# Splitting the weights ahead of the z Silu in the heads stage of a two-block transformer kernel

## The diff under test

In `act_heads` the split of the next slab's high part (`act_hi`) is issued at the head of every step. For the q and k slab (j = 0) that is where it was. For the v and z slab (j = 1) it was issued behind the z Silu and is now issued ahead of it. The number and the order of the splits stay the same, and no other engine's program is changed.

```diff
--- before.py
+++ after.py
@@ -2299,8 +2299,8 @@
         if n == BA_AT:
             act_hi(k)
             act_decay(k, layer)
+        act_hi(k)
         if j == 0:
-            act_hi(k)
             s.wait_ge(*k.qk_convolved.at(hd + 1))
             s.activation(k.qa[:, hd, :], k.cy[:, 0, :], ACT.Silu)
             s.activation(k.ka[:, hd, :], k.cy[:, 1, :], ACT.Silu).then_inc(*k.qk_silued.up())
```

## The program it belongs to

```python
def hybrid_mixer(u, w_in, conv_w, a_log, dt_bias, dn_norm, w_a, w_b, w_o):
    B, S, _ = u.shape
    proj = u @ w_in
    ...
    qkv = jax.nn.silu(causal_depthwise_conv(dn_qkv, conv_w))      # 4 taps, 8 heads of 128
    q, k, v = jnp.split(qkv, 3, axis=-1)
    q = l2norm(q.reshape(B, S, DN_HEADS, DN_HEAD_DIM)) * (DN_HEAD_DIM ** -0.5)
    k = l2norm(k.reshape(B, S, DN_HEADS, DN_HEAD_DIM))
    ...
    g = -jnp.exp(a_log.astype(jnp.float32)) * jax.nn.softplus(
        dn_a.astype(jnp.float32) + dt_bias.astype(jnp.float32))
    o_a = gated_delta_rule(q, k, v, g, beta).astype(u.dtype)
    o_a = rmsnorm(o_a, dn_norm) * jax.nn.silu(dn_z.reshape(B, S, DN_HEADS, DN_HEAD_DIM))
    ...
```

## Where the time went without the edit

| | |
|---|---|
| median of three runs | 2887.08 us |
| the profiled execution, its own time | 2887.71 us |
| span of its profile | 2886.4 us |
| TensorE matmuls busy, whole span | 2738.2 us (95%) |
| VectorE busy | 1992.5 us (69%) |
| ScalarE busy | 1239.3 us (43%) |
| heads stage, first layer, 1548 to 1650 us: TensorE / VectorE / ScalarE busy | 101.78 / 88.36 / 53.56 us of 102.00 |
| heads stage, second layer, 2306 to 2410 us: the same | 103.67 / 89.00 / 54.42 us of 104.00 |
| granted TensorE clock in these two stretches, share of full speed | 0.97 / 0.95 |
| first layer: VectorE's waits around the decay arithmetic | 1.51 us (for the small slab), 4.76 us (for ScalarE) |
| first layer: split of the 16-column slab, behind the first head's z Silu | 0.30 us |
| first layer: TensorE's wait for ScalarE's last Square (L2310) before the last column sums | 0.2 us |

### Its profile

The page is one execution under the profiler, slowest core; times in us unless marked ns, Lnnn a source line. Parts: engine busy times, 40 slices in busy tenths (PEclk is TensorE's granted clock), DMA queues, the critical chain, the costliest instruction groups (busy, mean ns, idle before and its releaser), DMA issues.

```text
span 2886.4 us, 61219 instructions
## 1 busy us (share of the span) xinstructions
PE 2738.2 (95%) x26612; PEld 2596.3 (90%) x26612; DVE 1992.5 (69%) x2888; ACT 1239.3 (43%) x1634; POOL 335.9 (12%) x332
## 2 busy tenths in 40 slices
PE   7999998999999997998999989999999999989999
PEld 5888886999999777997999988989999998988998
DVE  4787685777876797787656965666565587647654
ACT  2222323545444334434545523455464454144643
POOL 5000001102001121003110020021020202000301
PEclk9999999999999998999999999999999999999999
DMA  8355354799996685998666622456676664243664
GB/s 292 118 183 163 115 168 121 209 277 280 285 279 202 198 244 171 289 320 223 187 174 166 177 61 88 117 162 190 172 205 176 180 169 124 75 118 118 174 173 136
DMA packets 747401, 525.17 MB, mean 182 GB/s; under 512 B 19370, under 2 KB 711788, under 8 KB 747004
## 3 DMA queue, kind: packets, MB, share of 16 engines
q1 hardware_dynamic: 741808, 515.87, 62.0%
q0 software_dynamic: 4128, 5.06, 0.6%
q10 hardware_dynamic: 1196, 0.32, 0.0%
HBM read 520.07 MB, written 2.94 MB: 181 GB/s over the span
## 4 chain that ended last, share of the span: by engine, by line
PE 43%; DVE 9%; ACT 4%; issue 4%; DMA 1%; POOL 0%; DVEq 0%; SPq 0%; ACTq 0%; POOLq 0%
PE bank L519 12%; PE bank L520 12%; PE bank L521 12%; DVE weights_lo L498 3%; ACT weights_hi L487 2%; DVE conv_out L2377 2%; PE bank L2551 1%; PE bank L2543 1%; PE bank L2555 1%; PE bank L1520 1%; PE bank L548 1%; ACT mac_gate L2107 0%; DMA side_weights<-in_ada_w 0%; DVE mac_prod L2162 0%; DVE conv_out L2374 0%
## 5 line engine op out<-in xcount | busy, mean ns | idle before, releaser
L498 DVE TENSOR_TENSOR weights_lo<-weights_raw,weights_hi 128x2048 fp32r<-128x2048 f32 (+3 forms) x414 | 853.1, 2061 | 218.6 <-ACT weights_hi L487 218.3
L487 ACT ACTIVATE weights_hi<-weights_raw 128x2048 fp32r<-128x2048 f32 (+3 forms) x414 | 711.6, 1719 | 629.3 <-PE bank L521 473.8
L519 PE MATMUL bank<-ffn_in_hi,weights_hi 128*128 128x256 f32 x1184 | 336.1, 284 | 11.9 <-DVE ffn_in_lo L1290 9.7
L520 PE MATMUL bank<-ffn_in_lo,weights_hi 128*128 128x256 f32 x1184 | 332.2, 281 | 0.0
L521 PE MATMUL bank<-ffn_in_hi,weights_lo 128*128 128x256 f32 x1184 | 332.0, 280 | 0.0
L519 PE MATMUL bank<-mac_in_hi,weights_hi 128*128 128x256 f32 x1024 | 284.0, 277 | 3.1 <-DVE mac_prod L2159 1.9
L519 PE MATMUL bank<-mix_in_hi,weights_hi 128*128 128x256 f32 x960 | 277.3, 289 | 6.6 <-DVE mix_in_lo L2058 3.7
L520 PE MATMUL bank<-mac_in_lo,weights_hi 128*128 128x256 f32 x1024 | 282.9, 276 | 0.0
L521 PE MATMUL bank<-mac_in_hi,weights_lo 128*128 128x256 f32 x1024 | 282.9, 276 | 0.0
L520 PE MATMUL bank<-mix_in_lo,weights_hi 128*128 128x256 f32 x960 | 269.6, 281 | 0.0
L521 PE MATMUL bank<-mix_in_hi,weights_lo 128*128 128x256 f32 x960 | 269.3, 280 | 0.0
(11 more groups left out here) (437 smaller groups left out, 6985.7 us busy)
## 6 DMA issues: line engine op xcount, KB each, us to landing
weights_raw<-in_ffn_w SPq DMA_DIRECT2D x132, 512.0 KB, 6.5
weights_raw<-in_w_in SPq DMA_DIRECT2D x120, 512.0 KB, 5.2
side_weights<-in_ada_w SPq DMA_DIRECT2D x86, 576.0 KB, 4.7
weights_raw<-in_ffn_wg SPq DMA_DIRECT2D x88, 512.0 KB, 4.0
weights_raw<-in_ffn_wu SPq DMA_DIRECT2D x88, 512.0 KB, 5.4
weights_raw<-in_ffn_wd SPq DMA_DIRECT2D x64, 704.0 KB, 4.7
weights_raw<-in_ffn_w SPq DMA_DIRECT2D x48, 704.0 KB, 7.4
side_weights<-in_ada_w SPq DMA_DIRECT2D x112, 256.0 KB, 3.1
```

Source lines behind the costliest of these rows:

```text
L487: k.s.activation(k.w_hi[i % HIGHS][:, 0:n], k.raw[s % RING][:, 0:n], ACT.Copy).then_inc(*k.hi.up())
L498: k.v.tensor_tensor(k.w_lo[s % RING][:, 0:n], k.raw[s % RING][:, 0:n], k.w_hi[i % HIGHS][:, 0:n].bitcast(F32), ALU.subtract).then_inc(*k.l ...
L519: k.te.matmul(out, l[0], r[0], start=first, stop=False)
L520: k.te.matmul(out, l[0], r[1], start=False, stop=False)
```

## Measured

Run time went up by 0.76%.

Six timed runs of the changed kernel took 2908.86 to 2915.86 us, median 2912.11; the kernel before beside it 2887.39 us. The ratio is 1.0076, 95% interval 1.0058 to 1.0092, so the change costs 17 to 27 us. The ratio is an estimate over the runs and not the quotient of the two medians, which is 1.0086. In the second chip job (see the last experiment) the ratio was 1.0067 (1.0043 to 1.0090), 12 to 26 us. The profiled execution took 2906.46 us, three more executions of the same kernel 2905.94 to 2911.07 us.

The account below looks back on a forecast made before the run. The heads stage looks matmul-bound, but the prediction took its end to be set by VectorE's chain: 5 x 1.5 = 7.5 us a layer, 15 us over two layers, from 2887 to 2902 us, range 2897 to 2906.

Parts of the forecast that it names:

- the path: Heads stage: the split delays the z Silu, VectorE's bank copy waits for it, and TensorE's last column sums come later.
- The sum: Whole kernel: five heads at 1.5 us make 7.5 us in a layer, 15 us in two layers, giving 2902 us.
- The stall per head: VectorE ahead of the bank copy: the Silu ends near 1593.4, giving 1.5 us of new idle time in each head.
- Which heads count: Heads stage: only the third to the seventh lie on the chain, 7.5 us; first, second and eighth cost nothing.
- The end of the stage: TensorE's last column sums, first layer: they move from 1645.85 to about 1653.3, 7.5 us in each layer.
- What follows is matmuls in order, which move with them: TensorE behind the last column sums: matmuls in order move with the sums; no further loss counted there.
- The strongest way to the other side: Heads stage: TensorE, busy 101.78 of 102 us, has finished slabs enough to absorb VectorE's delay; 2887 us, chance of same 0.06.

Follow-up runs that it names:

- the second chip job: Job that served all four follow-up experiments, with 22 runs of the kernel before; the changed kernel in it took median 2903.93 us, ratio 1.0067.
- the last experiment: The changed kernel without any edit, profiled and timed again on the chip of the other three experiments, against the kernel before: median 2903.93 us, ratio 1.0067.

## Review

### Why the prediction was wrong

The forecast was 2902 us within 2897 to 2906; measured were 2912.1 us in the first job (ratio 1.0076) and 2903.9 us in the second (1.0067). The direction and the path were right. The sum missed one term, the half clock of TensorE behind a new idle time, 4 us in both layers. With it the forecast would have been 2906 us, the upper end of its range; the 6 us from there to the median of the first job are in no trace of the changed stage, and the range was too narrow for what this kernel scatters by. That the median of the second job, of four runs, lies in the range is the luck of that scatter, since the missing term was there too.

**Main cause of the outcome.** The weight split ahead of the z Silu delays that Silu by its own length, VectorE's copy of the v bank waits for the Silu, and from the third head on VectorE had no pause in which to take the delay up. With VectorE's wait taken away and the split left where the change put it, the kernel took 0.9999 of the time before (0.9986 to 1.0013). The loss of 12 to 27 us runs through that one wait.

**The stall per head: right.** Forecast was 1.5 us of new idle time on VectorE in each head; the changed kernel shows 1.57 us before the copy and 12.40 us from head to head instead of 10.90.

**Which heads count: right, as far as the runs resolve it.** The forecast counted the third to the seventh head, five of eight. With the split moved in the first, second and eighth head alone the kernel took 1.0004 of the time before (0.9991 to 1.0017), although VectorE idled 2.33 us in the second head and 2.52 us in the eighth. The trace of the changed kernel agrees. In the first layer the third head's v copy comes 1.5 us later behind the first q copy (41.80 us against 40.33), which is one stall, although the second head had stalled too; from there to the last column sums it takes another 6.0 us more (59.79 against 53.83), which is four. In the second layer it is 0.9 and 5.9 us. The reordering of just the five was not run by itself.

**The end of the stage, 7.5 us later in each layer: nearly right.** The last column sums (TensorE adds up the squares of the last head's q and k, which closes the chain through the heads) came 7.1 us later, measured from the first q copy (101.64 against 94.53 us, means of both layers); in the first layer 7.4. The step rested on a wait of TensorE of 0.2 us, which told that VectorE's chain, not the 101.78 us of busy matmuls, set the moment of the sums. It was a close call: in the kernel before, TensorE needs 11.45 us for a head (the rows below) and VectorE 10.90, so VectorE, which came late out of the decay arithmetic, was catching up by 0.55 us a head and was only just the later of the two at the end. Column sums of the kernel before, third, fourth and fifth head:

```profile
1593.74 0.31 PE L543 MATMUL bank<-ident_ones,squares 128*32 128x1 f32 x16
...
1605.19 0.31 PE L543 MATMUL bank<-ident_ones,squares 128*32 128x1 f32 x16
...
1616.64 0.31 PE L543 MATMUL bank<-ident_ones,squares 128*32 128x1 f32 x16
```

**"What follows is matmuls in order, which move with them": the step that failed.** The forecast let the work behind the last column sums follow at its old pace and so put that part at nothing. It moved, and became slower. When VectorE's chain falls behind, TensorE runs out of slabs and idles 4.0 us ahead of the last sums (3.8 in the second layer). Behind that idle time the granted clock is at half, the 1.2 GHz level, until 3.6 to 6.3 us behind the start of the sums, and from the sums to the first transposes it takes 7.5 to 8.8 us instead of 5.9. That is 2.1 us in a layer over the four layers profiled (mean 8.0), 4 us in all. With 30 matmuls in the idle time, and VectorE's stalls left in place, the clock stayed full, the 5.93 us came back in both layers and the ratio was 1.0052 (1.0034 to 1.0069), 15.0 us, about what the forecast had. The idle time could have been read ahead. An estimate from the trace before: VectorE at 12.40 us a head holds up a TensorE that needs 11.45 by 0.95 us a head at most, 3.8 us over the four steps from the third head's sums to the seventh's, so that at least 3.7 of the 7.5 us had to open as one idle time ahead of the last sums. The changed kernel shows 3.1 us of waits between slabs in the first layer, and the 4.0 us. The Trainium skill, TensorE: Matmul & The Clock Gate, Part 1, says that TensorE's clock is 1.2 GHz unless recent activity releases it to 2.4 GHz; by that rule, the trace agrees, with 1.00 ahead of the idle time and 0.50 behind it. The Trainium skill says in the same part that the moment at which activity brings the full clock back varies from run to run; the spread from 3.6 to 6.3 us, and with it that from 7.49 to 8.81 us, fits that. In one place of the same stage the measurement goes another way than that rule, and it decides: in the kernel before the granted clock was at half from 1572 to 1579 us, although TensorE had been busy in all of the 8 us ahead.

**The strongest way to the other side: rightly held unlikely.** It was that TensorE's lead would take up the delays. TensorE kept its own pace of 11.45 us only from the third head's sums to the fourth's (to the fifth's in the second layer), then it was held up too; and VectorE, the later of the two at the last sums, brought its whole delay there.

**The sum.** 7.1 and 2.1 us are 9.2 us in a layer, 18.4 us in both, against 19.3 us (12.4 to 26.0) and 21.9 us (16.7 to 26.6) from the two ratios. Measured straight from the first q copy to the scores, both layers together lost 18.1 us in one profile of the changed kernel and 18.8 us in the other, while their spans were 18.8 and 24.1 us above that of the kernel before. The 24.7 us between the medians of the first job hold more than the change: its own times of before spread from 2885.5 to 2899.9 us, and those of the second job from 2877.5 to 2892.9 in 22 runs. One source of the scatter is in the traces: in stretches of tens of microseconds the same back-to-back matmuls of 128x256 start every 113 ns or every 118 ns at a granted clock of 1.00. In one profile of the changed kernel the slow pace filled 1960 to 2120 us, in another profile of the same kernel it did not. What sets that pace was not tried and stays open. A range of 9 us took no account of it.

### What to carry to other kernels

Ahead of an operation that frees a shared resource (here a Silu that releases a bank pair to another engine), put nothing that is not urgent: both operations waited for the same slab, and the split had slack while the Silu had none. Where two engines are both nearly full in a stage, compare what each needs for one step of the pipeline (here 11.45 us and 10.90 us, and 12.40 us after the change) and look at the last join between them, where a wait of 0.2 us means that any delay of the other engine will come out nearly whole; and when a delay opens an idle time of several microseconds in TensorE, add the price of the half clock behind it.

### What the hardware showed beyond that

- TensorE's clock fell behind idle times of 4.0 and 3.8 us and cost 1.6 to 2.9 us each time, while waits of up to 0.9 us between slabs in the same stage left it at 1.00.
- An idle time is not the only thing that half clock follows. In both layers of all six profiles the clock fell once more, early in the heads stage, for 6.8 or 10.2 us, with TensorE busy in all of the 8 us ahead. What sets this off was not tried and stays open. In the kernel before, first layer, in windows of 2 us (window and its length in us, busy us of PE, PEld, DVE, ACT and POOL, granted clock, DMA share, GB/s):

```profile
1570.00:1572.00 2.00, 2.00 (x21) 2.00 (x20) 1.91 (x4) 1.19 (x2) 0.00 (x0) 1.00 1.06 306
1572.00:1574.00 2.00, 2.00 (x12) 2.00 (x12) 1.75 (x1) 0.00 (x0) 0.00 (x0) 0.53 0.82 204
```

- Thirty matmuls whose product nobody reads, put into such an idle time, brought the stretch behind it from between 7.5 and 8.8 us back to 5.93 us.
- The start-to-start time of identical, unwaited matmuls has two values, 113 and 118 ns, at the same granted clock. Over a stage of 135 us that is 5 us, a fifth of the difference between the medians of the first job.
